# Delta-branch l2 norms from high and low parts of the squares, at a later place in each head

## The edit

The squares are made twice on ScalarE, once rounded to fp32r (the high part) and once in float32; GpSimd subtracts one from the other and writes the low part, as fp32r, over the float32 squares (`CSQ` lies at the address of `CV0`, which is `VS` and `SQ`). The norm is then two fp32r matmuls per group that add up in the bank. The high part has a tile of its own; head 0's lies where later `b_qd` and its neighbours lie. The norm of q moves behind the last third of the dense product for v; the norm of the next head's k, with its logarithms and exponentials, moves one level later.

```diff
@@ order of the banks @@
-                slots = thirds("p1") + dense(Q_) + [("rep", 0), ("rep", 1)] + dense(V_)[:2] + normed(Q_) + dense(V_)[2:]
+                slots = thirds("p1") + dense(Q_) + [("rep", 0), ("rep", 1)] + dense(V_) + normed(Q_)
...
-                    slots += normed(K_) if nxt and l == LOW else []
+                    slots += normed(K_) if nxt and l == LOW + 1 else []
@@ GpSimd @@
+                        def split_squares(h, j):
+                            wait(pool, sqh, h, j + 1)
+                            wait(pool, sq, h, j + 1)
+                            pool.tensor_tensor(SQL[:, 0:T], SQ[:, 0:T], squares_hi(h, j), ALU.subtract).then_inc(sql.sem, 1)
+
                         def turn(h, scan, nxt):
                             if scan:
                                 unit_lower(h)
                                 WS.split_lo(pool, h, 3)
+                                split_squares(h, Q_)
                             if nxt:
                                 WS.split_lo(pool, h, 4)
...
                             if nxt:
                                 WS.split_lo(pool, h + 1, 1)
+                                split_squares(h + 1, K_)
                                 WS.split_lo(pool, h + 1, 2)
...
+                        split_squares(0, K_)
                         WS.split_lo(pool, 0, 3)
+                        split_squares(0, Q_)
@@ TensorE @@
                         def norm(ring_h, h, j):
-                            wait(pe, sq, h, j + 1)
+                            wait(pe, sql, h, j + 1)
                             for g, (a, w) in enumerate(GROUPS):
                                 bank = claim(ring_h, ("n", j, g))
-                                filled(pe.matmul(bank[:, 0:w], ones[:], SQ[:, a:a + w], start=True, stop=True), ring_h, ("n", j, g))
+                                pe.matmul(bank[:, 0:w], ones[:].bitcast(F32R), SQL[:, a:a + w], start=True, stop=False)
+                                filled(pe.matmul(bank[:, 0:w], ones[:].bitcast(F32R), squares_hi(h, j)[:, a:a + w], start=False, stop=True), ring_h, ("n", j, g))
...
                             for g in range(2):
                                 woven(h, V_, g, h, 2, steps)
+                            woven(h, V_, 2, h, 2, steps)
                             norm(h, h, Q_)
-                            woven(h, V_, 2, h, 2, steps)
...
                             for l in range(LOW, LEVELS):
                                 level(h, l)
-                                if nxt and l == LOW:
+                                if nxt and l == LOW + 1:
                                     norm(h, h + 1, K_)
@@ ScalarE @@
                         def squares(h, j, src):
                             wait(act, silus, h, j + 1)
+                            act.activation(squares_hi(h, j), src[:, 0:T], ACT.Square).then_inc(sqh.sem, 1)
                             act.activation(SQ[:, 0:T], src[:, 0:T], ACT.Square).then_inc(sq.sem, 1)
...
-                                if nxt and l == LOW:
+                                if nxt and l == LOW + 1:
                                     logs(h, K_)
-                                if nxt and l == LOW + 1:
+                                if nxt and l == LOW + 2:
                                     exps(h, K_)
-                                if nxt and l == LOW + 2:
                                     decays(h + 1)
```

More of the change, by code:

```diff
@@ L330, in build @@
             CW = [[cbuf(f"c_{n}{s}", [P, KT, P], F32R) for s in range(2)] for n in ("hi", "lo")]
+        with ExitStack() as alias:
+            cbuf = sbuf_in(alias)
+            cbuf("c_before_v0", [P, 2 * TP])
+            CSQ = cbuf("c_sq_lo", [P, TP], F32R)
         RI, RF, RA, RB = 0, 32, 64, 96
@@ L897, in delta @@
                 Z = QN
-                SQ = VS
+                SQ, SQL = VS, CSQ
+                SQH = sb("b_sq_hi", [P, T], F32R)
+                with ExitStack() as alias:
+                    qbuf = sbuf_in(alias)
+                    qbuf("b_before_qd", [P, 4 * TP])
+                    SQH0 = qbuf("b_sq_hi_first", [P, T], F32R)
                 KD, KBE, BV, WKT, QD = (sb(n, [P, TP]) for n in ("b_kd", "b_kbe", "b_bv", "b_wkt", "b_qd"))
@@ L901, in delta, with squares_hi @@
                 UM = DM
+                def squares_hi(h, j):
+                    return SQH0[:] if isinstance(h, int) and h == 0 else SQH[:]
                 REP8, AR = DM[:, 0:NCH * S8 * S8], DM[:, NCH * S8 * S8:2 * NCH * S8 * S8]
@@ L925, in delta @@
                 sq = event("b_squares", 2)
+                sqh, sql = event("b_squares_hi", 2), event("b_squares_lo", 2)
                 rn = event("b_norms", 2)
@@ L1313, in first_turn @@
                                 level(0, l)
-                                if l == LOW:
+                                if l == LOW + 1:
                                     norm(0, 1, K_)
```

## What the kernel has to compute

```python
def _l2norm(t):
    return t * lax.rsqrt(jnp.sum(t * t, axis=-1, keepdims=True) + EPS)
...
    cv, conv_buf = _causal_conv(qkv_b, conv_buf, conv_w)
    cv = jax.nn.silu(cv.astype(f32))
    q_b = _l2norm(cv[..., :W_B_QK].reshape(B, T, H_B, DK_B))
    k_b = _l2norm(cv[..., W_B_QK:2 * W_B_QK].reshape(B, T, H_B, DK_B))
    v_b = cv[..., 2 * W_B_QK:].reshape(B, T, H_B, DV_B)
...
    hb, S = _gated_delta(q_b, k_b, v_b, g, beta, S.astype(f32))
```

## Where the time went without the edit

| what | value |
|---|---|
| time, median of 3 runs | 2710.37 us (2708.34 to 2710.51) |
| profiled execution, span | 2706.9 us |
| TensorE busy over the span | 2596.5 us (96%) |
| VectorE, ScalarE, GpSimd busy | 43%, 24%, 23% |
| TensorE busy from 60 to 820 us (delta stage) | 738.03 of 760 us, granted clock 0.99 |
| TensorE idle before the norm matmuls (L1151), 60 to 820 us | 2.4 + 0.6 us |
| one square of 128 x 1088 on ScalarE (L1385) | 1.11 us |
| one subtraction of 128 x 1024 on GpSimd (L222, c_lo) | 2558 ns |

### Its profile

How to read it: one execution, slowest core, us unless ns; L and a number is a source line. 1 busy time by engine, 2 the same in 40 slices (tenths; PEclk the granted TensorE clock), 3 DMA queues, 4 the chain that set the end, 5 groups by cost and what they waited for, 6 DMA issues and landing times.

```text
span 2706.9 us, 40709 instructions
## 1 busy us (share of the span) xinstructions
PE 2596.5 (96%) x16287; PEld 2534.3 (94%) x16287; DVE 1157.1 (43%) x1943; ACT 648.2 (24%) x1352; POOL 621.8 (23%) x317
## 2 busy tenths in 40 slices
PE   7899999999998999995999999999999999999997
PEld 6889999999998899995899999999999999999897
DVE  5856556555652344344411415543133132234434
ACT  5645545455552211111100000010010010010112
POOL 2421212212111111120321323432212212113421
PEclk9999999999999999998999999999999999999998
DMA  4212112212201332553411312111111111111211
GB/s 155 82 46 74 40 58 74 57 34 73 62 20 41 107 52 79 98 73 32 129 40 46 112 41 91 59 47 47 40 46 47 44 43 47 40 47 40 74 37 66
DMA packets 235321, 165.31 MB, mean 61 GB/s; under 512 B 23211, under 2 KB 222443, under 8 KB 235151
## 3 DMA queue, kind: packets, MB, share of 16 engines
q1 hardware_dynamic: 216374, 154.69, 20.3%
q10 hardware_dynamic: 18832, 8.95, 2.3%
HBM read 135.84 MB, written 27.76 MB: 60 GB/s over the span
## 4 chain that ended last, share of the span: by engine, by line
PE 50%; DVE 1%; issue 1%; POOL 0%; ACT 0%; DMA 0%; DVEq 0%; ACTq 0%
PE bank L235 44%; PE bank L247 4%; PE bank L2699 1%; PE bank L2736 0%; DVE hlo L2863 0%; DVE hhi L2860 0%; POOL t_w_lo L222 0%; PE bank L2611 0%; DMA t_w_raw<-in_w_in_dram 0%; DVE hraw L3007 0%; DVE t_x L2929 0%; POOL hlo L2569 0%; DVE hlo L2996 0%; DVE hlo L2994 0%; PE bank L2730 0%
## 5 line engine op out<-in xcount | busy, mean ns | idle before, releaser
L235 PE MATMUL bank<-hhi,c_lo 128*128 128x384 f32 (+1 forms) x1344 | 475.5, 354 | 13.3 <-POOL c_lo L222 7.0
L222 POOL TENSOR_TENSOR t_w_lo<-t_w_raw,t_w_hi 128x1024 fp32r<-128x1024 f32 x112 | 271.1, 2421 | 924.1 <-DVE t_w_hi L217 924.1
L235 PE MATMUL bank<-hhi,c_hi 128*128 128x384 f32 (+1 forms) x1344 | 442.2, 329 | 0.0
L235 PE MATMUL bank<-hlo,c_hi 128*128 128x384 f32 (+1 forms) x1344 | 442.0, 329 | 0.0
L235 PE MATMUL bank<-t_rhi,t_w_lo 128*128 128x384 f32 (+1 forms) x1248 | 408.1, 327 | 2.7 <-issue 2.7
L235 PE MATMUL bank<-t_rhi,t_w_hi 128*128 128x384 f32 (+1 forms) x1248 | 407.8, 327 | 0.0
L235 PE MATMUL bank<-t_rlo,t_w_hi 128*128 128x384 f32 (+1 forms) x1248 | 407.5, 327 | 0.0
L235 PE MATMUL bank<-hhi,t_w_lo 128*128 128x384 f32 (+1 forms) x1224 | 399.8, 327 | 2.2 <-POOL t_w_lo L222 2.2
L235 PE MATMUL bank<-hhi,t_w_hi 128*128 128x384 f32 (+1 forms) x1224 | 400.0, 327 | 0.0
L235 PE MATMUL bank<-hlo,t_w_hi 128*128 128x384 f32 (+1 forms) x1224 | 399.7, 327 | 0.0
L235 PEld LDWEIGHTS bank<-hhi,c_lo 128*128 128x128 f32 x1344 | 254.9, 190 | 18.6 <-POOL c_lo L222 7.5
(11 more groups left out here) (373 smaller groups left out, 3579.9 us busy)
## 6 DMA issues: line engine op xcount, KB each, us to landing
b_w_raw<-in_w_in_dram SPq DMA_DIRECT2D x36, 512.0 KB, 4.0
t_w_raw<-in_w_up_dram SPq DMA_DIRECT2D x32, 512.0 KB, 3.9
t_w_raw<-in_w_down_dram SPq DMA_DIRECT2D x32, 512.0 KB, 3.8
a_w_raw<-in_w_in_dram SPq DMA_DIRECT2D x20, 512.0 KB, 5.3
t_w_raw<-in_w_in_dram SPq DMA_DIRECT2D x16, 512.0 KB, 3.7
b_gam<-ROWS_B SPq DMA_DIRECT2D x8, 576.0 KB, 5.1
b_kb<-ROWS_B SPq DMA_DIRECT2D x8, 576.0 KB, 3.4
b_eg<-ROWS_B SPq DMA_DIRECT2D x8, 576.0 KB, 4.4
```

Of the source, the lines that this page charges most:

```text
L222: pool.tensor_tensor(self.lo[j % 2][:, 0:kt, :], self.raw[j % self.rs][:, 0:kt, :], self.hi[j % 2][:, 0:kt, :], ALU.subtract).then_inc(sel ...
L235: ins = pe.matmul(out, a[:, k, :], b[:, k, :], start=(start and k == 0 and i == 0), stop=(stop and k == kt - 1 and i == 2))
```

## Timing with the edit

The kernel needs nearly the same time, 0.32% more.

The changed kernel took 2718.97 us (median of 5 runs, 2717.7 to 2725.58) against 2710.37 us before: ratio 1.0032, 95% interval 1.0021 to 1.0043. It is slower by 8.6 us, where 5 us of gain were forecast.

What follows compares the result with a forecast made beforehand. TensorE was taken to bound the delta stage, busy 738.0 of 760 us. A gain of 16.5 us less 11.5 us of waits gave 5 us net: likeliest 2705.5 us, range 2697 to 2712 us.

Steps and rivals of the forecast that it cites:

- the wait of wk: End of the last level: ScalarE's table load, exponentials and decays delay E's eviction; about 1.1 us in seven heads, 8 us lost.
- the wait for U: Scan step 7: a second 1.11 us square precedes U's copy and a TensorE norm is gone; 0.5 us in seven heads, 3.5 us.
- the step that failed by its sign: VectorE's and GpSimd's parts, the subtraction costing about 2.6 us, have idle room before the norms that need them.
- The gain: On TensorE, 16 norms save about 0.85 us each, 13.5 us; the 3.0 us wait for squares goes too: 16.5 us.
- strongest way to slower: Both waits double and the first head's longer ScalarE queue adds some: about 2717 us; slower by over 0.2% had chance 0.08.

## Afterwards

### Why the prediction was wrong

The prediction held that the one-pass norms save 16.5 us, that two new waits cost 11.5 us, and that the kernel ends 5 us faster. It ended 8.6 us slower. (A turn is the work on one head. In it come four levels, each a product z, a product e and a transpose, with the norm of the next head's k among them; then the product wk. U is a value that ScalarE copies out for step 7 of the previous head's scan. A landmark product, once in each head, marks the turns.)

**Main cause.** The change moves the norm of the next head's k, with its logarithms and exponentials, one level later, and this alone costs 12.8 us in seven turns. With only that move taken back, the one-pass norms and all their extra work kept, the kernel took 2705.75 us, against 2718.97 us with the move and 2710.53 us for the old kernel beside it (ratio 0.9983, 0.9973 to 0.9992). The format pays; its new place cost more than it paid.

**What failed in the prediction.** It priced the extra work of VectorE and GpSimd at nothing, because they have idle room; but GpSimd's subtraction held VectorE up, and head 0 came out 5.7 us longer than forecast. Of the 12.8 us that the move costs it had the wait of wk right (8 us), and priced at nothing the cover that the norm gave VectorE at its old place (4.1 us). It put the wait for U at half of its size (3.2 us).

**The wait of wk: right.** The prediction put ScalarE's table load, the exponentials of the norm and those of the decay tile (the decays) ahead of the eviction of the last level's e, and expected 1.1 us in each of seven heads. The trace has a wait of 0.98 us before wk, and wk starts 1.15 us later behind e than it did (2.93 against 1.78 us), 8 us in seven turns. With the decays alone moved away from there the wait was gone and seven turns were 6.4 us shorter.

**The second level: left out of the sum.** The prediction counted what the norm's new place loads on ScalarE, not what its old place loses. There the norm stood between the transpose of the first level and the next z product and gave VectorE time. In the changed kernel VectorE reaches the z eviction of the second level late and TensorE waits. Timeline of TensorE in the changed kernel:

```profile
458.04 2.02 PE L1233 MATMUL bank<-b_d,b_at 128*128 128x128 f32 x16
460.33 2.05 PE L1233 MATMUL bank<-b_e,c_q 128*128 128x128 f32 x16 [0.27 <-DVE c_q L1778]
```

and of VectorE and GpSimd there:

```profile
454.24 1.49 DVE L1778 TENSOR_TENSOR c_q<-bank,b_sm 128x384 f32<-128x384 f32 x3 [2.31 <-PE bank L1233]
455.65 1.00 DVE L1634 COPY b_hg<-GTB 128x36 f32 x1
...
454.13 2.49 POOL L1100 TENSOR_TENSOR c_sq_lo<-c_v,b_sq_hi 128x1088 fp32r<-128x1088 f32 x1 [12.90 <-ACT c_v L1409]
```

The old kernel's copy at this place:

```profile
449.46 0.17 DVE L1611 COPY b_hg<-GTB 128x36 f32 x1
```

The copy of 36 columns took 0.17 us there and 1.00 us here: it ends (456.65) as GpSimd's subtraction ends (456.62). From the first level's z product to the third's, the norm itself taken out, the changed kernel needs 9.87 us (464.25 - 453.30 - 1.08) and the old one 9.28 us (458.27 - 447.11 - 1.88): 0.59 us per turn, 4.1 us in seven. With the norm back at its old place the copy is held up as long (1.08 us), and TensorE does not wait, because it runs the norm meanwhile. So the hold alone costs nothing. The lost cover alone would, by an estimate from these rows, cost next to nothing too: VectorE begins the second level's z eviction at 459.73 us, and 0.83 us earlier would be 0.86 us behind the z product's start, as in the old kernel (454.40 - 453.54). It takes both; no run takes GpSimd's subtraction away at this place alone, so this share is read from the trace and not shown by a run.

**Head 0: the step that failed by its sign.** The prediction said that the parts of VectorE and GpSimd "have idle room before the norms that need them". The norm did not wait for GpSimd's subtraction, but VectorE did. Timeline of VectorE in the old kernel:

```profile
90.96 1.28 DVE L784 TENSOR_TENSOR g_r<-g_cum,g_m 32x1088 f32<-32x1088 f32 x1
```

and of VectorE and GpSimd in the changed kernel:

```profile
91.53 3.53 DVE L788 TENSOR_TENSOR g_r<-g_cum,g_m 32x1088 f32<-32x1088 f32 x1
...
91.38 2.55 POOL L1100 TENSOR_TENSOR c_sq_lo<-c_v,b_sq_hi_first 128x1088 fp32r<-128x1088 f32 x1 [0.45 <-ACT c_v L1409]
```

The 2.25 us that VectorE's operation is longer go down the chain: gate rows, ScalarE's exponentials of them, the logarithms of the norm, the bank that the norm's third group needs. TensorE waits 3.30 us there (0.63 us in the old kernel), and behind the wait its granted clock drops to half; the kernel with the norm of k put back, which has the same head 0, shows the same 0.50 at 105 to 107 us behind a wait of 3.32 us. Busy times by stretch (us, then PE, PEld, DVE, ACT, POOL, the granted clock, the DMA share and GB/s):

```profile
101.00:103.00 2.00, 0.00 (x0) 0.00 (x0) 1.67 (x3) 1.98 (x2) 0.22 (x1) 1.00 0.13 16
105.00:107.00 2.00, 2.00 (x10) 2.00 (x9) 0.00 (x0) 1.99 (x2) 0.15 (x1) 0.50 0.05 9
```

At 0.50, the 1.2 GHz level, twelve matmuls of 320 columns start 0.27 us apart instead of 0.15, 1.4 us in all. Head 0 was to be about 2.3 us shorter (two norms and a wait of 0.6 us) and became 3.4 us longer, from the SiLU of its k to the first landmark. With GpSimd's subtraction for head 0's k cut to one column, and that norm in float32, VectorE's operation took 1.28 us and head 0's part 56.2 us, as in the old kernel (56.4 us); with the subtraction at full width, its result unused, 3.52 us and 58.25 us. The Trainium skill states the rule (SBUF — State Buffer, "Who interferes with whom"): a VectorE instruction with two SBUF inputs contends with a GpSimd instruction that reads SBUF, one in a two-port mode contends with GpSimd's, and whoever issues first holds the shared ports for its whole instruction. This trace agrees: both inputs of the 3.53 us operation lie in SBUF, the copy is held too, and the eviction at 454.24, with one input in a bank, keeps its 1.49 us beside the same subtraction. The trace of the old kernel had the sign already: a copy of 8 columns, 0.16 us long just before, took 2.39 us beside a 2.40 us subtraction of GpSimd that had started 0.03 us ahead of it.

```profile
87.98 2.39 DVE L773 COPY g_mprev<-g_mp 32x8 f32<-32x8 f32 x1
```

On the clock, the Trainium skill (TensorE: Matmul & The Clock Gate, "What's actually happening") says that the default state is the throttled one and that activity lifts it; the rows above have half the clock right behind the idle stretch.

**The copy of U: right in kind, too small.** The prediction gave 0.5 us per turn to a second square of q before ScalarE's copy of U, together with the norm that no longer fills TensorE's time there. The wait is 0.76 us. Timeline of TensorE in the changed kernel:

```profile
509.30 0.49 PE L1197 MATMUL bank<-b_u,b_kd 128*128 128x128 f32 x2 [0.76 <-ACT b_u L1428]
```

With the squares moved behind that copy the wait was gone and seven turns were 6.2 us shorter. Six of these waits lie between the first landmark and the last, so each costs 1.0 us.

**The gain: nearly right.** A norm of k is 0.80 us shorter on TensorE (0.85 was forecast). The norm of q and its old wait of 0.35 us were to give 1.2 us per turn. From the landmark to the first level's z product a turn took 55.5 us in the old kernel and 54.1 us with the squares of q moved: 1.4 us.

**The sum.** Between the first landmark and the last lie 13 of the 16 norms, seven waits of wk and six of U, so the forecast for the seven turns was about -2.1 us, and that for head 0 -2.3 us. Measured were +5.1 and +3.4 us. Of the 7.2 us of error in the turns 4.1 us are the second level and 3.2 us the wait for U; smaller errors of the other terms nearly cancel. Head 0 gives another 5.7 us: 2.7 us of longer wait and 1.4 us of half clock stand in its rows, and the rest was not followed. The prediction's strongest way to slower, 2717 us, came near the measured time by luck: it had both waits doubled and a longer queue of ScalarE in head 0, but only the wait for U doubled, and head 0 was held up through VectorE. With the norm of k back at its old place, the squares of q behind the copy of U, and GpSimd's subtraction for head 0's k cut to one column (that norm in float32), the kernel took 2696.2 us, ratio to the old one 0.995 (0.9931 to 0.9968).

### What to carry to other kernels

When work moves along a bottleneck engine's queue, price both places: what the new one piles up, and which wait of another engine the old one covered. An idle GpSimd is not free room: before giving it a tensor operation, look which VectorE operations run in the same microseconds and what hangs on them. Where the executions of a kernel scatter by more than the effect, the distance between two landmarks of the trace can tell the price of an edit more cleanly than the median: here three kernels with the same code in their turns agreed within 0.4 us over seven turns, while the ten times of one kernel spread over 5.7 to 11.6 us.

### What the runs showed of the hardware

VectorE's 32 x 1088 subtraction, 1.28 us alone, took 3.53 and 3.52 us when GpSimd's 2.55 us subtraction had started 0.15 and 0.17 us ahead of it. In each of seven turns of the changed kernel a 36-column copy took 1.00 to 1.45 us instead of 0.17 and ended within 0.1 us of GpSimd's subtraction. So even a tiny operation paid the whole rest of GpSimd's instruction. An idle stretch of 3.30 us on TensorE was followed by a granted clock of 0.50 at 105 to 107 us; in the kernel with the unused subtraction an idle stretch of 2.6 us was followed by 1.00. The half clock cost head 0 about 1.4 us (twelve matmuls at 0.27 instead of 0.15 us).
